# One layer's Mamba scan: dt moved into the exponent, half of a product moved to ScalarE, a read-out folded by GpSimd

## The edit

- `xt` is now a plain copy of x, all eight heads in one ScalarE instruction, where `xdt` took eight scaled copies. The factor dt moves into the exponent: the bias of the exponentials becomes log(dt) - cum in place of -cum. The logarithm is taken once ahead of the scan, during the projection, by ScalarE, with one more VectorE operation.
- `xend`, one VectorE product over eight heads before, is made for four heads by ScalarE (four scaled copies in `take_front`) and for four by VectorE.
- The read-out of the sample's state: GpSimd adds the two halves of the 128 products into `fold` (64), and VectorE sums these 64, one step later than before. GpSimd's addition stands between its scaling of the state and its mask addition.

```diff
@@ StepSizes.dve_all
-        do(dve.tensor_scalar(negcum[:], cum[:], -1.0, None, ALU.mult))
+        do(dve.tensor_scalar(log_dt_cum[:], dtr[:], TINY, None, ALU.max))
         dve.tensor_copy(cumt[:], pct[0:H, :]).then_inc(ready, 1)
         dve.wait_ge(exped, 1)
         do(dve.tensor_tensor(wend[:], dend[:], dtr[:], ALU.mult))
+        do(dve.tensor_tensor(log_dt_cum[:], log_dt_cum[:], cum[:], ALU.subtract))
@@ StepSizes.act_d
-        act.activation(self.dend[:], self.dend[:], ACT.Exp).then_inc(self.exped, 1)
+        act.activation(self.dend[:], self.dend[:], ACT.Exp)
+        act.activation(self.log_dt_cum[:], self.log_dt_cum[:], ACT.Ln).then_inc(self.exped, 1)
@@ scan
+    BY_ACT = HPG // 2
-        xdt = s.sb("sc_xdt", [P, 2, HPG, HEAD_P])
+        xt = s.sb("sc_xt", [P, 2, HPG, HEAD_P])
+        fold = s.sb("sc_fold", [P, 2, HC, STATE // 2])
@@ gpsimd
+            def fold_read(v):
+                pool.wait_ge(read_out, v + 1)
+                if v >= 2:
+                    pool.wait_ge(read_summed, v - 1)
+                pool.tensor_tensor(fold[:, v % 2], hc[:, :, 0:STATE // 2], hc[:, :, STATE // 2:], ALU.add).then_inc(
+                    folded, 1)
...
                 scale(v)
+                fold_read(v)
                 if v + 2 < STEPS:
                     hide_future(v + 2)
@@ tensor
-                    mm = pe.matmul(pyd[:, e, :], m[:, v % 2, e, :], xdt[:, v % 2, e, :], start=True, stop=True)
+                    mm = pe.matmul(pyd[:, e, :], m[:, v % 2, e, :], xt[:, v % 2, e, :], start=True, stop=True)
@@ scalar, decays
-                    ins = act.activation(at_e, at_e, ACT.Exp, bias=negcum[:, k, g * HPG + e:g * HPG + e + 1])
+                    ins = act.activation(at_e, at_e, ACT.Exp, bias=log_dt_cum[:, k, g * HPG + e:g * HPG + e + 1])
@@ scalar, take_front
-                for e in range(HPG):
-                    ins = act.activation(xdt[:, v % 2, e, :], px[:, e, :], ACT.Copy,
-                                         scale=dtr[:, k, g * HPG + e:g * HPG + e + 1])
+                act.copy(xt[:, v % 2], px[:])
+                for e in range(BY_ACT):
+                    ins = act.activation(xend[:, v % 2, e, :], px[:, e, :], ACT.Copy,
+                                         scale=wend[:, k, g * HPG + e:g * HPG + e + 1])
@@ vector, weigh
-                dve.tensor_tensor(xend[:, v % 2], px[:], of_heads(wend, v), ALU.mult)
+                dve.tensor_tensor(xend[:, v % 2, BY_ACT:], px[:, BY_ACT:], of_heads(wend, v, BY_ACT), ALU.mult)
@@ vector, read_state
                 dve.wait_ge(stepped, (v + 1) * PAIRS)
+                if v:
+                    dve.wait_ge(folded, v)
...
                 ins.then_inc(read_out, 1)
-                dve.wait_ge(read_out, v + 1)
-                o(dve.tensor_reduce(y_s[:, g * 2 + k // 2, (k % 2) * HC:(k % 2 + 1) * HC], hc[:], AX_X, ALU.add))
-                o.settle()
+
+            def sum_read(v):
+                g, k, _ = where(v)
+                dve.wait_ge(folded, v + 1)
+                dve.tensor_reduce(y_s[:, g * 2 + k // 2, (k % 2) * HC:(k % 2 + 1) * HC], fold[:, v % 2], AX_X,
+                                  ALU.add).then_inc(read_summed, 1)
@@ vector, the loop over the steps
                     step(v)
                     add_dx(v - 1)
+                    sum_read(v - 1)
                     read_state(v)
                     if v + 1 < STEPS:
                         weigh(v + 1)
                 take_in(v)
+            sum_read(STEPS - 1)
```

More of the change, by code:

```diff
@@ L620, with __init__ @@
 LOG1P_TERMS = 7
+TINY = 2.0e-38
 class StepSizes:
-    def __init__(self, s, d, c, dt_raw, ec, wend, cdec, negcum, dtr, dxs, scratch, pct, pex):
+    def __init__(self, s, d, c, dt_raw, ec, wend, cdec, log_dt_cum, dtr, dxs, scratch, pct, pex):
         H = SSD_HEADS
         self.d, self.c, self.dt_raw, self.dxs = d, c, dt_raw, dxs
-        self.ec, self.wend, self.cdec, self.negcum, self.dtr = ec, wend, cdec, negcum, dtr
+        self.ec, self.wend, self.cdec, self.log_dt_cum, self.dtr = ec, wend, cdec, log_dt_cum, dtr
         self.t, self.ab, self.e, self.sq, self.p, self.dts, self.dta = (
@@ L655, in dve_all @@
         t, ab, e, sq, p, a, cum, dend = (self.t, self.ab, self.e, self.sq, self.p, self.a, self.cum, self.dend)
-        wend, negcum, dtr, cumt = self.wend, self.negcum, self.dtr, self.cumt
+        wend, log_dt_cum, dtr, cumt = self.wend, self.log_dt_cum, self.dtr, self.cumt
         act_order, pe_order, ready, exped = self.act_order, self.pe_order, self.ready, self.exped
@@ L746, in pe_sums, with scan @@
         mm.then_inc(self.pe_order, 1)
-def scan(nc, d, c, xbct, zt, dxs, dtr, ec, wend, cdec, negcum, scratch):
+def scan(nc, d, c, xbct, zt, dxs, ec, wend, cdec, log_dt_cum, scratch):
     W = HPG * HEAD_P
@@ L797, in scan @@
             "turned", "weighed_d", "gained", "gated", "dve"))
-        diag_ready, on_rows, outer, stepped, read_out = (s.sem("sc_" + x) for x in (
-            "diag_ready", "on_rows", "outer", "stepped", "read_out"))
+        diag_ready, on_rows, outer, stepped, read_out, folded, read_summed = (s.sem("sc_" + x) for x in (
+            "diag_ready", "on_rows", "outer", "stepped", "read_out", "folded", "read_summed"))
         landed, stored = [s.sem(f"sc_landed{u}") for u in range(TT)], [s.sem(f"sc_stored{u}") for u in range(TT)]
@@ L1000, in _, with of_heads @@
             o = Order(dve, dve_order)
-            def of_heads(t, v):
+            def of_heads(t, v, first=0):
                 g, k, _ = where(v)
-                return t[:, k, g * HPG:(g + 1) * HPG].unsqueeze(2).broadcast_to([P, HPG, HEAD_P])
+                return t[:, k, g * HPG + first:(g + 1) * HPG].unsqueeze(2).broadcast_to([P, HPG - first, HEAD_P])
             def weigh(v):
                 dve.wait_ge(taken, v + 1)
-                dve.tensor_tensor(xend[:, v % 2], px[:], of_heads(wend, v), ALU.mult)
+                dve.tensor_tensor(xend[:, v % 2, BY_ACT:], px[:, BY_ACT:], of_heads(wend, v, BY_ACT), ALU.mult)
                 dve.wait_ge(exped, v + 1)
@@ L1080, in _ @@
             dve.wait_ge(sample_x, 2)
+            dve.wait_ge(read_summed, STEPS)
             dve.tensor_tensor(xdt_s[:], xdt_s[:], y_s[:].rearrange("p s k -> p k s"), ALU.add).then_inc(sample_x, 1)
@@ L2940, in build_layer @@
                 dt_raw = s.sb("dt_raw", [SSD_HEADS, COLS])
-                ec, wend, cdec, negcum, dtr = (s.sb("t_" + n, [P, TT, SSD_HEADS]) for n in (
-                    "ec", "wend", "cdec", "negcum", "dtr"))
+                ec, wend, cdec, log_dt_cum, dtr = (s.sb("t_" + n, [P, TT, SSD_HEADS]) for n in (
+                    "ec", "wend", "cdec", "log_dt_cum", "dtr"))
                 dxs = s.sb("dxs", [P, DI, 2, DEC])
@@ L2946, in build_layer @@
                     project_ssd(nc, d, c, tiles_of_c, h, zt, xbct, dt_raw, gates_raw, w,
-                                (ec, wend, cdec, negcum, dtr, dxs),
+                                (ec, wend, cdec, log_dt_cum, dtr, dxs),
                                 mixed[0:SSD_HEADS].rearrange("p a b -> p (a b)")[:, D_INNER:2 * D_INNER])
-                scan(nc, d, c, xbct, zt, dxs, dtr, ec, wend, cdec, negcum, mixed)
+                scan(nc, d, c, xbct, zt, dxs, ec, wend, cdec, log_dt_cum, mixed)
             w = SplitWeights(Stage(nc, ctx), "ms", d["w_ssd_merge"])
```

## What the kernel has to compute

```
prompt, chunk of 128 positions, head by head:
  y[i]   = sum_{j<=i} exp(cum[i] - cum[j]) * dt[j] * (C[i] . B[j]) * x[j]  +  exp(cum[i]) * (C[i] . state)
  state  = exp(cum_end) * state + sum_j exp(cum_end - cum[j]) * dt[j] * B[j] x[j]
sample, one position per sequence:
  state  = exp(dt * a) * state + dt * x B
  y      = sum_n state[:, n] * C[n]
then  y = (y + d * x) * silu(z)
```

## The kernel as it stood

| | before |
|---|---|
| median of 3 runs | 1924.01 us (1923.92 to 1927.75) |
| the profiled execution's own time | 1924.66 us |
| span of the profile | 1922.8 us |
| TensorE matmul busy | 1714.7 us (89%) |
| VectorE busy | 952.0 us (50%) |
| ScalarE busy | 706.0 us (37%) |
| GpSimd busy | 661.6 us (34%) |

### One profiled run, no edit

The page is one execution under the profiler, slowest core; times in us unless marked ns, Lnnn a source line. Parts: engine busy times, 40 slices in busy tenths (PEclk is TensorE's granted clock), DMA queues, the critical chain, the costliest instruction groups (busy, mean ns, idle before and its releaser), DMA issues. The chain is left out here.

```text
span 1922.8 us, 34212 instructions
## 1 busy us (share of the span) xinstructions
PE 1714.7 (89%) x13098; PEld 1553.8 (81%) x13098; DVE 952.0 (50%) x1538; ACT 706.0 (37%) x1513; POOL 661.6 (34%) x346
## 2 busy tenths in 40 slices
PE   6999986877997997889987895998998899999999
PEld 6999983546997997456656895987798799999999
DVE  4477668995411562167761213432222568887300
ACT  4333337884411431145540323334332333333211
POOL 2344335653343333044540431002233244434343
PEclk9999998897998998989998897999998899999999
DMA  4222326433223334040003222543523222222233
GB/s 138 78 88 88 98 71 212 171 114 110 78 87 107 115 100 151 0 132 1 1 16 117 99 77 89 162 176 123 225 79 110 78 88 87 88 97 87 80 91 117
DMA packets 60517, 193.50 MB, mean 101 GB/s; under 512 B 6966, under 2 KB 19766, under 8 KB 57014
## 3 DMA queue, kind: packets, MB, share of 16 engines
q1 hardware_dynamic: 59126, 190.30, 29.8%
q10 hardware_dynamic: 1312, 2.14, 0.4%
HBM read 174.47 MB, written 22.14 MB: 102 GB/s over the span
## 5 line engine op out<-in xcount | busy, mean ns | idle before, releaser
L254 POOL TENSOR_TENSOR mm_ring<-mm_raw,mm_ring 128x1024 fp32r<-128x1024 f32 x94 | 229.2, 2440 | 530.8 <-ACT mm_ring L231 362.6
L264 PE MATMUL up_pp<-h,mm_ring 128*128 128x260 f32 x2016 | 242.4, 283 | 3.0 <-POOL mm_ring L254 3.0
L264 PEld LDWEIGHTS up_pp<-h,mm_ring 128*128 128x128 f32 x2016 | 242.3, 188 | 3.2 <-ACT up_conv_s L2786 3.2
L231 ACT CAST mm_ring<-mm_raw 128x1024 fp32r<-128x1024 f32 x106 | 111.3, 1052 | 340.7 <-PE up_pp L264 228.6
L264 PE MATMUL ssd_pp<-h,ssd_ring 128*128 128x260 f32 x1920 | 233.3, 284 | 3.0 <-POOL ssd_ring L254 3.0
L264 PEld LDWEIGHTS ssd_pp<-h,ssd_ring 128*128 128x128 f32 x1920 | 232.7, 190 | 3.2 <-ACT gates_raw L515 3.2
L264 PE MATMUL up_pp<-act_t,mm_ring 128*128 128x260 f32 x1344 | 165.0, 286 | 6.8 <-POOL mm_ring L254 6.8
L264 PEld LDWEIGHTS up_pp<-act_t,mm_ring 128*128 128x128 f32 x1344 | 164.5, 192 | 7.1 <-issue 7.1
L254 POOL TENSOR_TENSOR ssd_ring<-mixed,ssd_ring 128x1024 fp32r<-128x1024 f32 x42 | 102.4, 2441 | 169.0 <-ACT ssd_ring L231 153.1
L264 PE MATMUL nq_pp<-h,nq_ring 128*128 128x260 f32 x960 | 122.9, 289 | 10.5 <-POOL nq_ring L254 10.5
L264 PEld LDWEIGHTS nq_pp<-h,nq_ring 128*128 128x128 f32 x960 | 119.9, 193 | 11.5 <-issue 10.7
(11 more groups left out here) (422 smaller groups left out, 3078.5 us busy)
## 6 DMA issues: line engine op xcount, KB each, us to landing
mm_raw<-in_w_up SPq DMA_DIRECT2D x44, 512.0 KB, 3.6
mixed<-in_w_ssd SPq DMA_DIRECT2D x42, 512.0 KB, 3.6
mem_ring<-in_mem_kv SPq DMA_DIRECT2D x16, 1024.0 KB, 6.4
ms_raw<-in_w_ssd_merge SPq DMA_DIRECT2D x24, 512.0 KB, 3.6
mm_raw<-in_w_mkv_qm SPq DMA_DIRECT2D x24, 512.0 KB, 3.6
nq_raw<-in_w_qk SPq DMA_DIRECT2D x20, 512.0 KB, 3.6
sc_seg<-cum_rows SPq DMA_DIRECT2D x16, 512.0 KB, 4.9
mixed<-in_ssd_state SPq DMA_DIRECT2D x16, 512.0 KB, 4.1
```

The source lines that it names most:

```text
L231: act.copy(self.ring[:, b % 2, 0], self.raw[:, b % 2]).then_inc(self.high, 1)
L254: pool.tensor_tensor(self.ring[:, u, 1], self.raw[:, u], self.ring[:, u, 0].bitcast(F32), ALU.subtract).then_inc(self.low, 1)
L264: last = pe.matmul(out(n), self.ring[:, b % 2, wn, k], x[:, xn, chunk + k, part], start=start and k == 0 and wn + xn == 0, stop=stop and k ...
```

## Timing with the edit

The edit hardly moved the run time (-0.37%).

The changed kernel takes 1917.6 us (median of six, 1917.14 to 1919.48), the kernel before 1924.9 us (median of six beside it): a ratio of 0.9963, 95% interval 0.995 to 0.9975, or 7.3 us less. The profiled spans, 1915.5 and 1922.8 us, differ by the same 7.3 us.

The account below looks back on a forecast made before the run. VectorE was taken to bound the scan, with ScalarE's exponentials binding next. Of 0.9 us taken from VectorE a step, 0.45 us returns; 15 x 0.45 = 6.8 us less, 1924.0 to 1917.2 us, range 1912.5 to 1920.5.

Parts of the forecast that it names:

- VectorE binds the scan before: Scan's sixteen steps: VectorE runs almost without a gap, 9.13 us between products `m`, so what it loses shortens the kernel.
- VectorE loses 0.63 us of the reduction and 0.30 us of xend: Each scan step: reduction 1.25 to about 0.63 us, `xend` 0.61 to about 0.31 us, together 0.9 us on VectorE.
- ScalarE binds next, its part ahead of the exponentials 0.24 us shorter: Scan step: exponentials leave `m` 0.17 us slack; copies ahead go from 1.58 to 1.34 us, so 0.24 us earlier.
- m 0.45 us earlier, VectorE waits the other half microsecond: Scan step: `m` comes 0.41 us earlier, perhaps 0.5; VectorE waits the other half microsecond for ScalarE's exponentials.
- GpSimd's fold fits in its wait, the late mask being the strongest danger: Scan step: GpSimd's extra sum, some 1.3 us, fits its almost 4 us wait; delayed masked rows could give 1927 us.
- The price named for a late mask: Scan: masked rows 0.5 us a step beyond the slack lengthen steps by 0.2 us each, kernel 1927 us; slower given 0.03.
- The logarithm costs nothing: Projection ahead of the scan: logarithm and one small VectorE operation fall beside weight matmuls and cost nearly nothing.
- Fifteen equal steps of 0.45 us make 6.8 us: Whole scan: 15 x 0.45 us gives 6.8 us less, 1924.0 to 1917.2 us.

## Review

### Why the prediction was right

The measured 1917.6 us lies 0.4 us from the forecast. The main cause of the gain: VectorE was freed of 1.05 us a scan step, and of this 0.47 us came back (9.13 to 8.66 us), as much as ScalarE's side let through. ScalarE's exponentials, which VectorE's product `m` needs, had had a slack of 0.14 us; the list ahead of them became 0.31 us shorter and they themselves 0.03 us (2.50 to 2.47). The rest VectorE now spends ahead of `m`, 0.49 us of it counted as a wait for ScalarE. With all of `xend` given back to VectorE, so that ScalarE's list is another 0.80 us shorter, the step fell to 8.34 us and the kernel took 15.5 us less than before, though VectorE works more.

- *VectorE binds the scan before.* Right. With `xend` halved, dt in the exponent and the reduction left whole, the step fell by 0.26 us, just what VectorE lost, it had no wait ahead of `m`, and the kernel took 1918.85 us, 5.5 us less than before.
- *VectorE loses 0.63 us of the reduction and 0.30 us of xend.* The second term was near: 0.26 us. The first was too small. In the kernel with the fold and all of `xend` on VectorE the step is 8.34 us, 0.79 us less than 9.13: 0.65 us of reduction, 0.12 us of waiting for the products to be written, which the sum one step later does not need, and about 0.02 us of small gaps. It did not matter for the time, since VectorE waited for ScalarE.
- *ScalarE binds next, its part ahead of the exponentials 0.24 us shorter.* Right in the main, with a term 0.07 us too small: from `br` to the exponentials the list went from 1.74 to 1.43 us, because the copy of 512 columns from PSUM lets the next instruction start after 0.47 us (forecast 0.55). The four scaled copies took 0.80 us (forecast 0.79). ScalarE does not bind by itself, though: it waits 1.56 us a step for VectorE's updates of the sample state. What binds is a loop of both engines: 3.69 us from `m` to the outer products that wait for these updates, 1.03 us of outer products, 1.43 us to the exponentials and 2.50 us to the next `m`.
- *m 0.45 us earlier, VectorE waits the other half microsecond.* 0.47 us and a wait of 0.49 us. With GpSimd's fold alone, ScalarE's list as before, the step fell by only 0.14 us, the wait was 0.56 us and the kernel took 1922.22 us, 2.2 less than before. So the slack that VectorE could use on its own was 0.14 us (forecast 0.17).
- *GpSimd's fold fits in its wait, the late mask being the strongest danger.* That it fits is right. Done twice, 1.27 us more a step, the fold left the ordinary steps at 8.66 us and the kernel 8.8 us under the one before. GpSimd had waited 3.40 us in an ordinary step, less than the forecast's 4, since the mean of 57.3 us over fifteen holds longer waits of up to 6.9. The price named for a late mask, 0.2 us a step for 0.5 us beyond the slack, does not follow from the rows: what lies beyond all slack lengthens the step by itself.
- *The logarithm costs nothing.* Nothing speaks against it: the scan's first matmul starts at 285.58 us, before at 285.53, and in other profiles up to 1.8 us later, one without the logarithm among them.
- *Fifteen equal steps of 0.45 us make 6.8 us.* The total was near, the parts were not, and that they add up is partly luck. The second `m` was held by ScalarE already before and came 0.1 us earlier. Of the fourteen intervals behind it thirteen gave about 0.47 us each, 6.2 us in all; one gave nothing, 9.27 us in both profiles, as TensorE's clock had fallen to 1.2 GHz (granted 0.50) and ScalarE's outer products waited for its matmul. The end of the scan gave 1.4 us that nobody had counted. In the profile of before the granted clock fell from 1.00 to 0.50 some 2 us ahead of the last sixteen matmuls, and they took 3.68 us; in that of after it fell some 2.5 us ahead of them and came back inside them (0.83 over their stretch), and they took 2.26 us. A shorter scan is not needed for that: with GpSimd's fold alone, where the fourteen intervals took 125.1 us (125.9 before), the clock was 1.00 and they took 2.00 us, and in the three other variants 1.90 to 2.21. Only one execution of the kernel before is profiled, so whether it always ends at the lower clock is open, and the cause of these 1.4 us with it.

The Trainium skill, page Perfetto Trace Analysis, section Optimizing Scalar/DVE Operations, says that when VectorE is saturated it may make sense to move some of its work to ScalarE, and that moving work between GpSimd and VectorE might not help since they share a read port of SBUF. Without the fold, while VectorE had no wait, four heads' copies on ScalarE, in the room left by the plain copy of x, agreed with the first: the step fell by 0.26 us. With the fold in, the same four copies lengthened it by 0.32 us. The second did not show here: the addition moved to GpSimd freed VectorE of 0.79 us, with VectorE's other instructions as long as before (`hc` 1.27 and 1.28 us, `m` 1.22 and 1.21 us). Both of these read one operand from PSUM; products with both operands in SBUF were not tried beside GpSimd. The same page's section Optimization Strategy, to look for the gaps of the engine in the stretch of interest and for what ends them, is what leads to the 0.49 us.

### What to carry to other kernels

When an engine without gaps is relieved, look at how late its inputs come: the gain of a step is no more than the slack of the next engine's list plus what that list is shortened by. This holds for work that lies off the loop that closes the step, as all that was moved here does: the stretch of VectorE inside the loop, from `m` to the outer products, stayed at 3.69 us. Here taking 0.79 us from VectorE alone gave 0.14 us, and shortening ScalarE's list as well gave 0.79 us. Work shared out between two engines should be weighed again after each other relief: half of `xend` on ScalarE, in the room that the plain copy of x had made, helped while VectorE bound and cost 0.32 us a step once it no longer did.

### What the runs showed of the hardware beyond that

- On ScalarE one plain copy of 512 columns from PSUM took 0.47 us from its start to the next, and eight scaled copies of 64 columns, the same elements, 1.58 us, about 0.20 us each. The number of instructions is only part of that. A plain copy of 128 columns took 0.16 us, so by these two rows 384 columns more cost 0.31 us, and eight plain copies of 64 columns would take about 0.9 us (an estimate). The rest, about 0.09 us each, would be the scale read from a tile, which was not tried alone.
- A VectorE instruction that waits by semaphore for the result of the one ahead of it starts 0.12 us later than one that does not: 1.31 us against 1.19 us behind the two `hc` products, and `y` likewise, 0.71 to 0.72 us between its product and its sum, where independent instructions of 512 columns follow each other after 0.60 us. The Trainium skill, page VectorE: DVE Perf Modes, section The DRAIN you can't avoid, reports a chain of eight copies that a semaphore after each made no longer. No run here repeats that chain; in these rows the wait for the result just ahead does cost 0.12 us.
- VectorE and TensorE are tied through ScalarE. With TensorE at a granted clock of 0.50 its 512-column matmuls `pbs` took 2.02 us for two, about 1.1 us at 1.00, and only the intervals that open a group grew by it, by 0.9 us before (9.27 against 8.40) and 1.3 us after (9.27 against 7.93).
